# The order of ScalarE's and GpSimd's work on an older pair's last weight quarter and the next pair's first, in the mixing runs of a two-layer hybrid block

### What is the reference?

```python
h = rmsnorm(x, norm_mix)
proj = h @ w_in
cb, cc, cu, q, k, v, g, ga, gb = jnp.split(proj, split_points, axis=-1)
y_conv = short_conv_mixer(cb, cc, cu, conv_w, w_conv_out)   # uses cb as a gate
y_ret = retention_mixer(q, k, v, g, positions, ret_norm, w_ret_out)
merged = jax.nn.sigmoid(ga) * y_conv + jax.nn.sigmoid(gb) * y_ret
x = x + merged @ w_o
```

### Which lines change?

In the mixing runs ScalarE now copies A22 of a pair right behind the copy of its third product (`keep_third`), and A11 and S3 of the next pair behind that; before, A11 came ahead of `keep_third`, and S3 ahead of A22. GpSimd subtracts A22 ahead of the next pair's A11. The other runs keep their order, as do TensorE and VectorE.

```diff
 # GpSimd, for each step j of a run
                         if j:
                             piece_lows("S1", m)
-                        if j + 1 < pairs:
-                            piece_lows("A11", m + 2)
-                        if j:
-                            piece_lows("A22", m)
+                        if n in MIX_RUNS:
+                            if j:
+                                piece_lows("A22", m)
+                            if j + 1 < pairs:
+                                piece_lows("A11", m + 2)
+                        else:
+                            if j + 1 < pairs:
+                                piece_lows("A11", m + 2)
+                            if j:
+                                piece_lows("A22", m)
                         if j + 1 < pairs:
                             piece_lows("A12", m + 2)
 # ScalarE, mix_run
                     copy_first(n)
                     piece_highs("S1", n)
+                    keep_third(n)
+                    if j:
+                        piece_highs("A22", n)
                     if more:
                         piece_highs("A11", n + 2)
-                    keep_third(n)
-                    if more:
                         piece_highs("S3", n + 2)
-                    if j:
-                        piece_highs("A22", n)
                     if not more:
                         block_high(n0 + 2 * pairs, n)
                     keep_second(n)
```

### Where does the old version spend its time?

The page is one execution under the profiler, slowest core; times in us unless marked ns, Lnnn a source line. Parts: engine busy times, 40 slices in busy tenths (PEclk is TensorE's granted clock), DMA queues, the critical chain, the costliest instruction groups (busy, mean ns, idle before and its releaser), DMA issues.

```text
span 2423.4 us, 36468 instructions
## 1 busy us (share of the span) xinstructions
PE 2409.6 (99%) x12952; PEld 2047.6 (84%) x12952; DVE 1524.5 (63%) x2172; ACT 1026.6 (42%) x1583; POOL 1406.9 (58%) x1690
## 2 busy tenths in 40 slices
PE   9999999999999999999999999999999999999999
PEld 7888999888998888889998889988777777888887
DVE  7897736568766768967365666648866665623333
ACT  5333445242453533334452424524577776322222
POOL 6556566656766755566666567567342335555554
PEclk9999999999999999999999999999999999999999
DMA  5223232342433432232423424343211212333332
GB/s 192 86 65 100 70 131 88 107 151 76 163 128 107 169 92 87 70 95 82 127 83 110 148 79 165 141 166 107 63 53 40 62 49 70 89 104 94 104 90 93
DMA packets 64943, 248.20 MB, mean 102 GB/s; under 512 B 7200, under 2 KB 9888, under 8 KB 63520
## 3 DMA queue, kind: packets, MB, share of 16 engines
q1 hardware_dynamic: 62496, 218.13, 28.8%
q10 hardware_dynamic: 2304, 28.17, 2.9%
HBM read 244.17 MB, written 2.10 MB: 102 GB/s over the span
## 4 chain that ended last, share of the span: by engine, by line
PE 89%; DVE 5%; ACT 2%; issue 1%; POOL 1%; DVEq 1%; DMA 1%; SPq 0%; ACTq 0%; POOLq 0%
PE ps L723 84%; PE ps L1112 1%; PE ps L1125 1%; DMA w_raw<-weights 1%; PE ps L1141 1%; DVE ps L2280 1%; PE ps L1080 1%; POOL set_lo L641 1%; POOL w_lo L620 1%; ACT set_hi L1432 1%; ACT prob L1813 1%; DVE set_lo L2287 0%; DVEq L2274 0%; PE ps L1146 0%; DVE set_lo_f L2280 0%
## 5 line engine op out<-in xcount | busy, mean ns | idle before, releaser
L620 POOL TENSOR_TENSOR w_lo<-w_raw,w_hi 128x256 fp32r<-128x256 f32 x1256 | 1048.5, 868 | 705.4 <-ACT w_hi L1365 478.6
L723 PE MATMUL ps<-H_hi,w_hi 128*128 128x512 f32 x1232 | 492.7, 400 | 0.4 <-DVE H_lo L2695 0.4
L723 PE MATMUL ps<-H_hi,w_lo 128*128 128x512 f32 x1232 | 480.4, 390 | 0.0
L723 PE MATMUL ps<-H_lo,w_hi 128*128 128x512 f32 x1232 | 479.9, 390 | 0.0
L1365 ACT ACTIVATE w_hi<-w_raw 128x1024 fp32r<-128x1024 f32 x235 | 246.5, 1054 | 355.7 <-PE ps L723 355.5
L641 POOL TENSOR_TENSOR set_lo<-w_raw,set_hi 128x256 fp32r<-128x256 f32 x264 | 224.0, 874 | 159.7 <-ACT set_hi L1432 159.7
L723 PE MATMUL ps<-A_lo,w_hi 128*128 128x512 f32 x744 | 289.8, 389 | 0.0
L723 PEld LDWEIGHTS ps<-H_hi,w_hi 128*128 128x128 f32 x1232 | 231.4, 188 | 54.3 <-issue 8.9
L723 PEld LDWEIGHTS ps<-H_lo,w_hi 128*128 128x128 f32 x1232 | 231.6, 188 | 50.0 <-issue 4.5
L723 PEld LDWEIGHTS ps<-H_hi,w_lo 128*128 128x128 f32 x1232 | 231.3, 188 | 48.8
L723 PE MATMUL ps<-A_hi,w_hi 128*128 128x512 f32 x688 | 268.6, 390 | 0.1
(11 more groups left out here) (350 smaller groups left out, 5091.3 us busy)
## 6 DMA issues: line engine op xcount, KB each, us to landing
w_raw<-weights SPq DMA_DIRECT2D x403, 512.0 KB, 3.6
mod_w<-mod_weights ACTq DMA_DIRECT2D x8, 3072.0 KB, 11.0
toeplitz<-biases SPq DMA_DIRECT2D x14, 128.0 KB, 2.2
out<-X SPq DMA_DIRECT2D x7, 256.0 KB, 2.0
X<-x SPq DMA_DIRECT2D x3, 512.0 KB, 7.8
decay_sb<-decay ACTq DMA_DIRECT2D x1, 1024.0 KB, 7.0
ctx_sb<-context ACTq DMA_DIRECT2D x1, 1024.0 KB, 13.9
X<-x SPq DMA_DIRECT2D x2, 256.0 KB, 4.1
```

What stands on the lines that cost most here:

```text
L620: last = nc.gpsimd.tensor_tensor(lo[:, c:c + LOW_COLS], w_raw[:, q, c:c + LOW_COLS], hi[:, c:c + LOW_COLS].bitcast(F32), ALU.subtract)
L723: mm = nc.tensor.matmul(dst, w[l], xs[r], start=start and a == 0, stop=stop and a == 2, skip_group_check=joined)
```

### How long did it take before?

| | |
|---|---|
| median of 3 runs | 2426.14 us |
| the profiled execution: its own time, its span | 2425.18 us, 2423.4 us |
| TensorE (PE) busy | 2409.6 us, 99% |
| VectorE (DVE), ScalarE (ACT), GpSimd (POOL) busy | 63%, 42%, 58% |
| granted TensorE clock, from 0 to 1500 us in stretches of 100 us | 1.00 in each |
| share of the chain that ended last: PE L723 | 84% |

### What was predicted before the run?

TensorE was taken to bound the kernel, stopping briefly for VectorE. 3.2 us from 16 steps plus 1.2 us from four, less 0.2 us in each of two, made about +4 us: 2430.0 us, range 2426.5 to 2433 us.

### Did it help?

The kernel needs nearly the same time, 0.25% more.

With the change the kernel took 2431.89 us (median of 10 runs, 2431.36 to 2432.36), against 2425.66 us before (10 runs): 6.23 us more, a ratio of 1.0025 with an interval of [1.0017, 1.0033]. The forecast was 2430.0 us, in a range of 2426.5 to 2433 us. The measured ratio is that of a slowdown by more than 0.2%, which had a chance of 0.38, against 0.55 for a time within 0.2%; the lower end of the interval does not exclude the latter.

The account below looks back on a forecast made before the run.

Parts of the forecast that it names:

- The path: Mixing runs, VectorE's chain ending each step: whatever delays S3's low part lengthens the step one for one.
- The size of a step: Steps with an older A22: S3's low part starts 0.2 us later, in 16 such steps, 3.2 us in all.
- A run's second step: Among the 16 steps at 0.2 us; where VectorE was already late, about 0.3 us more. No first-step delay was counted.
- The gain of two steps: Two steps of the mixing runs that waited 0.7 us before: each gains some 0.2 us.
- The steps with slack: Few steps with slack or VectorE already late: about 0.3 us more each, four of them 1.2 us.
- The weights come earlier: VectorE's wait of up to 1.7 us for weights before S3's sum mostly goes, as A22's low part is made earlier.
- The feared stretch of VectorE's chain: GpSimd's moved subtractions stretch VectorE's chain 0.4 us in 16 steps, giving 2436 us; no own chance, slower overall 0.38.

### Why was the prediction right, and where its sum was small?

The prediction expected 2430.0 us, 4 us more than before; 2431.89 us was measured, 6.2 us more. The mechanism was right, and the sum of its steps too small by 2.2 us.

The main cause of the measured 6.2 us is the place of S3's copy in ScalarE's order. TensorE's next A11 waits for VectorE to take the older pair's first output; VectorE does so at the end of a chain that begins with S3's low part, which needs S3's copy from ScalarE. The change puts that copy behind A22's and A11's, and in most steps A22's must first wait until TensorE has used the older A22. With S3's copy alone put back ahead of A22's, and all else of the change kept, the kernel took 2421.62 us instead of 2431.89 us, less even than the 2425.83 us of before.

- **The path, forecast rightly.** The prediction said that a delay of S3's low part lengthens the step one for one. S3's low part started 4.37 us behind the first product's copy before, 4.63 us after, and 4.12 us with S3's copy moved up one place, between A22's and A11's; the steps took 10.36, 10.64 and 10.13 us. The rest, from S3's low part to the next first copy, was 5.99 to 6.01 us in all three.
- **The size of a step, mis-sized.** The sum took 0.2 us for an ordinary step; most show 0.28 us (10.36 to 10.64 us). It let A22's, A11's and S3's copies start 0.49 us apart, from a row where the copy ahead reads PSUM. Behind A22 and A11, which are read from SBUF, the next copy starts 0.53 us later (290.24 us is 1.06 us behind 289.18 us); twice 0.04 us is what was missing.
- **A run's second step, mis-sized.** The sum held 16 steps, those with an older A22, and TensorE stopped in just these. But in a run's first step too A11's copy now stands between that of the third product and S3's, and from one copy of the first product to the next it takes 7.55 us instead of 7.29 us. TensorE loses nothing there; ScalarE enters the second step late, and A22's copy there did not wait for TensorE at all. The stop at the end of the second step grew by 0.8 us in the eight-pair runs (0.3 to 1.1 us), where the sum took 0.5 us at most.
- **The gain of two steps, wrong.** The second steps of the four-pair runs, which waited 0.7 us before, were to gain 0.2 us each. Their stop grew by 0.6 us (0.7 to 1.3 us), for the same reason. With GpSimd's order alone it stayed at 0.7 us: the earlier weights gained nothing there. These two steps and the two of the eight-pair runs hold about 1.8 us of the missing 2.2 us.
- **The steps with slack, nearly right.** They lost 0.56 us (10.08 to 10.64 us), near the 0.5 us taken.
- **The weights come earlier, right, and worth nothing here.** The prediction expected VectorE's waits for weights ahead of S3's sum to go, mostly. VectorE's waits for weights ahead of its sums, 14.5 us before, are gone. S3's sum was ready at 288.29 us in one step, and its copy began at 290.24 us: the time gained turned into waiting for ScalarE. With GpSimd's order alone, and ScalarE's of before, the kernel took 2421.87 us, 4.0 us less than before. So the change holds a gain of 4.0 us, and ScalarE's order on top of it costs 10.0 us. On top of GpSimd's old order the same part costs 5.9 us (2431.71 against 2425.83 us), because there late weights delay S3's sum already (in the step from 284.83 us of before its sum waited 0.75 us for them).
- **The feared stretch of VectorE's chain did not come.** The rival was that GpSimd's moved subtractions stretch VectorE's chain. From S3's low part on VectorE's rows last 0.69 to 0.70 us, 0.68 to 0.70 us before, though GpSimd works beside the first of them (289.89 to 293.00 us).

ScalarE is busy for 42% of the span before and after; its load says nothing of this cost. The Trainium skill, page "PSUM — Partial Sum Buffer", section "Engine vs sequencer instructions", states that the queues of ScalarE, VectorE and GpSimd are strictly first in, first out. The traces agree: S3's copy, ready at 288.29 us, stood behind A22's copy, which waited for TensorE until 289.18 us.

### What carries over to other kernels?

A copy that waits for another engine delays all that stands behind it in its engine's order, so the operations that feed the bottleneck's release belong ahead of it, or at most right behind it: one place of about 0.5 us decided here between 2422 and 2432 us. When a change reorders two engines, try each engine's part alone; here one part gained 4 us and the other hid that and cost 6 us more. Follow a delay past the step in which it arises, too: here the first step of a run made ScalarE late and stopped nothing, and TensorE paid for it at the end of the second.

### What did the runs show of the hardware?

In the mixing runs' steps a copy of 128x512 on ScalarE lasts 0.61 to 0.64 us when it reads SBUF, and the copy behind it starts 0.51 to 0.54 us after it; one that reads PSUM lasts 0.57 to 0.61 us, with 0.47 to 0.50 us to the next. So a queue of them is worked off faster than its durations add up. The Trainium skill, page "ScalarE: Activation LUTs", section "What ACT_TABLE_LOAD costs", gives 186 ns and 0.833 ns per element for an instruction with immediate scale and bias, with an overlap of 93 ns; an estimate from that for 512 elements is 0.61 us, and 0.52 us apart. The copies from SBUF agree with it; those from PSUM come 0.02 to 0.05 us closer.

S3's sum, which reads both operands from SBUF, took 0.70 us at 287.59 us after the change, while GpSimd was idle, and 1.06 and 1.07 us at 307.74 and 318.33 us, where GpSimd subtracted for part of that time; VectorE's low part of S3, which reads one operand from PSUM, stayed at 0.69 us at 290.85 us beside GpSimd. The Trainium skill, page "SBUF — State Buffer", section "Who interferes with whom", says that a VectorE instruction with two SBUF inputs contends with a GpSimd instruction that reads SBUF, and that one with at most one does not; these rows agree.
